# Forgetting attention on one core: TensorE takes two units of keys at a time

**Profile.** One profiled execution on the slowest core, in us unless ns is written; L12 is line 12 of the kernel. 1 busy time (PEld: TensorE's weight loads), 2 busy tenths in 40 slices (PEclk: granted clock), 3 DMA queues, 4 the chain that ended last, 5 costly groups with the idle time before them and its releaser, 6 DMA issues. The chain is left out here.

```text
span 3346.0 us, 44733 instructions
## 1 busy us (share of the span) xinstructions
PE 3055.3 (91%) x16452; PEld 2201.3 (66%) x16452; DVE 1543.9 (46%) x3622; ACT 998.1 (30%) x1596; POOL 750.4 (22%) x427
## 2 busy tenths in 40 slices
PE   6589999998799977999979999889999999998799
PEld 2378887886577856888868888744444445443567
DVE  1632222211677638431127621076676766772433
ACT  0411222211555644210263221024443333433100
POOL 1300000000000002000002000147766766777000
PEclk7688999998899988999859998879999999998899
DMA  9421112212466524111022211242133213301874
GB/s 341 168 77 70 51 73 82 74 46 110 147 214 196 163 100 160 73 70 48 32 98 96 77 71 38 76 120 85 42 103 106 87 40 96 106 30 44 270 238 127
DMA packets 265609, 355.09 MB, mean 106 GB/s; under 512 B 24028, under 2 KB 156124, under 8 KB 265361
## 3 DMA queue, kind: packets, MB, share of 16 engines
q1 hardware_dynamic: 263044, 344.10, 31.1%
q0 software_dynamic: 2304, 8.39, 0.7%
q10 hardware_dynamic: 72, 0.07, 0.0%
HBM read 250.15 MB, written 102.10 MB: 105 GB/s over the span
## 5 line engine op out<-in xcount | busy, mean ns | idle before, releaser
L2185 POOL TENSOR_TENSOR at_p_sum<-at_p_sum,at_p 128x1024 f32<-128x1024 f32 (+3 forms) x264 | 541.1, 2049 | 95.6 <-ACT at_p L2041 84.1
L2041 ACT ACTIVATE at_p<-psum 128x1024 f32<-128x1024 f32 (+1 forms) x320 | 286.9, 897 | 515.0 <-PE psum L1881 512.5
L2087 DVE CUSTOM_DVE_ANT_0 psum<-psum,at_f_wide 128x512 f32<-128x512 f32 (+3 forms) x640 | 376.6, 630 | 0.3 <-issue 0.3
L1961 PE MATMUL psum<-at_p,at_v 128*64 128x512 f32 (+3 forms) x1280 | 306.2, 557 | 0.1
L637 PE MATMUL psum<-kv_w_hi,kv_h_hi 128*128 128x512 f32 (+1 forms) x640 | 245.0, 383 | 17.4 <-DVE kv_h_lo L543 17.4
L638 PE MATMUL psum<-kv_w_lo,kv_h_hi 128*128 128x512 f32 (+1 forms) x640 | 245.0, 383 | 0.0
L639 PE MATMUL psum<-kv_w_hi,kv_h_lo 128*128 128x512 f32 (+1 forms) x640 | 244.8, 383 | 0.0
L974 POOL TENSOR_TENSOR kv_hs_lo<-kv_stage,kv_hs_hi 128x64 fp32r<-128x64 f32 x1 | 0.3, 319 | 1077.7 <-ACT kv_hs_hi L725 1077.7
L637 PE MATMUL psum<-gla_w_hi,gla_h_hi 128*128 128x512 f32 x512 | 201.2, 393 | 0.0
L638 PE MATMUL psum<-gla_w_lo,gla_h_hi 128*128 128x512 f32 x512 | 200.2, 391 | 0.0
L639 PE MATMUL psum<-gla_w_hi,gla_h_lo 128*128 128x512 f32 x512 | 199.9, 390 | 0.0
(11 more groups left out here) (442 smaller groups left out, 6523.1 us busy)
## 6 DMA issues: line engine op xcount, KB each, us to landing
mod_w<-in_ada_w SPq DMA_DIRECT2D x12, 2048.0 KB, 18.3
at_f_wide<-F SPq DMA_DIRECT2D x32, 512.0 KB, 6.0
at_page<-in_cache_k SPq DMA_DIRECT2D x32, 512.0 KB, 3.5
gla_w_raw<-in_gla_w_in SPq DMA_DIRECT2D x6, 2048.0 KB, 8.3
mod_w<-in_kv_ada_w SPq DMA_DIRECT2D x4, 2048.0 KB, 9.9
v_gla<-gla_stage SPq DMA_DIRECT2D x32, 256.0 KB, 2.0
sg_gla<-gla_stage SPq DMA_DIRECT2D x32, 256.0 KB, 2.0
gl_sg<-sg_gla SPq DMA_DIRECT2D x16, 512.0 KB, 4.2
```

What stands on the lines that cost most here:

```text
L1961: mm = pe.matmul(bank_o[half[a], skip:NB], v[u][:, i, half[a]], p_tile[e % PT][:, a, skip:NB], start=(i == 0), stop=(i == R * G + R - 1), ...
L2041: act.activation(p_tile[e % PT][:, :, skip:NB], pair_of(bank_st[e % 2])[:, :, skip:NB], ACT.Exp)\
L2087: op = dve.tensor_tensor_reduce(pair_of(at(n))[:, a, 0:w], pair_of(at(n))[:, a, 0:w], f_wide[:, a, c * NB:c * NB + w], 1.0, -3.0e38, ALU.s ...
L2185: pool.tensor_tensor(p_sum[s][:, :, skip:NB], p_sum[s][:, :, skip:NB], p_tile[e % PT][:, :, skip:NB], ALU.add).then_inc(p_added, 1)
```

**Old kernel.**

| what | value |
|---|---|
| time, median of 3 runs | 3346.74 us (3343.22 to 3355.38) |
| profiled execution, its own time | 3347.65 us |
| span of the profile | 3346.0 us |
| granted TensorE clock, mean of the span | 0.92 |
| PE busy, whole span | 3055.3 us (91%) |
| 2400 to 2600 us: PE, DVE, ACT, POOL busy of 200 us | 189.66, 138.51, 78.25, 140.46 us |
| granted clock in 2400 to 2600 us | 0.98 |
| exponential (ACT, L2041), mean of 320 | 897 ns |

**Task.**

```python
s = jnp.einsum('bhqd,bkhd->bhqk', q_blk, k_all)
s = s + fq_blk.transpose(0, 2, 1)[..., None] - f_k[:, :, None, :]
s = jnp.where((kpos[None, :] <= qpos[:, None])[None, None], s, -jnp.inf)
p = jax.nn.softmax(s, axis=-1)
return jnp.einsum('bhqk,bkhd->bqhd', p, v_all)
```

**Change tried.** TensorE's loop takes the units in pairs. It waits once, for the exponential of the unit just ahead of the pair, then does the masks of both units' logits, the maxima of the first slot, the logits of both units, the maxima of the second slot, the turning operation of the first slot, the value products of the two units of the last pair, and the turning operation of the second slot. The lists of ScalarE, VectorE, GpSimd and the queues stay as they are.

```diff
--- before.py
+++ after.py
@@ -1936,7 +1936,7 @@
                         pe.wait_ge(f_loaded, 32 * h + 32)
                     if i == 0:
                         pe.wait_ge(m_stored, 64 * (NG * h + G) + 64 + 64)
-                    pe.wait_ge(p_ready, UN * h + e + 1)
+                    pe.wait_ge(p_ready, UN * h + e + 2)
 
                 def logits(j, u, e):
                     G, i = exp_units[e]
@@ -1974,33 +1974,45 @@
                     if kind == "spread":
                         spread_out(j, u, base, a, n)
 
-                def unit(j, u, e):
-
-                    slot = slots_of(j, u)[e]
-                    maxes = [(whose(who, j, u), t, c, n) for who, kind, t, c, n in slot if kind == "max"]
-                    if e < UN:
-                        G, i = exp_units[e]
-                        logits_wait(j, u, e)
-                        if i >= R * G:
-                            masks(bank_st[e % 2], (i - R * G) * P, g.hide_kq)
-                    for at, t, c, n in maxes:
-                        if c == t // R:
+                def logits_masks(j, u, e):
+                    G, i = exp_units[e]
+                    if i >= R * G:
+                        masks(bank_st[e % 2], (i - R * G) * P, g.hide_kq)
+
+                def maxima_of_slot(j, u, e):
+                    for who, kind, t, c, n in slots_of(j, u)[e]:
+                        if kind == "max":
+                            at = whose(who, j, u)
                             max_wait(*at, t, c, n)
-                            masks(bank_max, t % R * P, g.hide_qk)
-                    for at, t, c, n in maxes:
-                        if c != t // R:
-                            max_wait(*at, t, c, n)
-                        maxima(*at, t, c)
-                    if e < UN:
-                        logits(j, u, e)
-                    for who, kind, a, b, n in slot:
+                            if c == t // R:
+                                masks(bank_max, t % R * P, g.hide_qk)
+                            maxima(*at, t, c)
+
+                def turn_of_slot(j, u, e):
+                    for who, kind, a, b, n in slots_of(j, u)[e]:
                         turn_op(*whose(who, j, u), before(j, u), kind, a, b, n)
+
+                def two_units(j, u, e):
+
+                    logits_wait(j, u, e)
+                    for x in (e, e + 1):
+                        logits_masks(j, u, x)
+                    maxima_of_slot(j, u, e)
+                    for x in (e, e + 1):
+                        logits(j, u, x)
+                    maxima_of_slot(j, u, e + 1)
+                    turn_of_slot(j, u, e)
                     if e:
-                        weigh_v(j, u, e - 1)
+                        for x in (e - 2, e - 1):
+                            weigh_v(j, u, x)
+                    turn_of_slot(j, u, e + 1)
 
                 def step(j, u):
-                    for e in range(UN + 1):
-                        unit(j, u, e)
+                    for e in range(0, UN, 2):
+                        two_units(j, u, e)
+                    turn_of_slot(j, u, UN)
+                    for x in (UN - 2, UN - 1):
+                        weigh_v(j, u, x)
 
                 pe.sem_inc(p_used, PT)
                 for who, kind, a, b, n in first_slots:
```

**Effect.** New time over old: 1.0265, so slower.

The changed kernel takes 3435.27 us (median of 4 runs, 3433.64 to 3440.66) against 3346.49 us (4 runs as well), a ratio of 1.0265 with a 95% interval of 1.0251 to 1.0278: 89 us slower.

The account below looks back on a forecast made before the run. The prediction took nearly always busy TensorE, its own order and its waits, to set the attention stage's time. It summed 3347 - 40 (turns) + 16 (masks) + 27 (copies) + 40 (VectorE) = 3390 us, predicting 3388, between 3330 and 3440.

Parts of the forecast that it names:

- Fewer turns between 64-row and 128-row products: TensorE, attention stage: changes of product form made once for two units, saving 0.2 to 0.3 us for 160 pairs, say 40.
- ten masks a step: TensorE: masks ahead of maxima in ten odd slots of forty cost two more 0.1 us turns, 80 times, 16 us.
- the 24 forecast as net: TensorE: 40 us gained by fewer turns, less 16 us lost to masks between 64-row products.
- The copies at the block ends: ScalarE's finished-block copy waits for later value products, delaying the second exponential TensorE needs; 24 to 30 us in eight steps.
- VectorE in slot order with one buffer of maxima: 0.5 us new waiting for about fifteen slots with turns a step, 60 us, perhaps 20 replacing waits of today.
- The sum, 3390 us: Whole kernel: 3347 less 40 for turns, plus 16 masks, 27 copies and 40 VectorE.
- the likeliest case, 3388: Whole kernel: predicted 3388 us, between 3330 and 3440; chance of slower 0.68, within half a per cent 0.14.
- The strongest way to the other side: VectorE's extra work fits gaps, copies hide; only gain less masks left, 3320 us; chance of faster overall 0.18.

**Why the direction was right and the size too small.**

The main cause of the 89 us is that TensorE waits for VectorE's reduction of the maxima: such waits rose from 22 to 91 us, and with a reduction of 128 columns alone the same change costs 25 us instead of 89. Second comes the copy of a finished block on ScalarE, which now delays the second exponential of a pair: 37 us of waits, and 25 us of time came back when the copy alone was put behind that exponential. Third, TensorE's clock stood at the lower level, 1.2 instead of 2.4 GHz, for 78 us of the eight steps instead of 24, which by estimate costs another 24 us. Against the three stand some 36 us that the pairs save. Point by point:

- Fewer turns between 64-row and 128-row products, 32 to 48 us, less 16 us for ten masks a step that now stand between 64-row products: the saving holds, the price of the masks does not. A full pair takes 4.53 us against two times 2.37, that is 0.21 us saved, and with VectorE's reduction narrowed and the copy moved the pairs stood level with single units although they waited 34 us more. A mask adds 0.24 us ahead of second maxima (0.98 us with it, 0.74 without, from the last logits to the sums) and added 0.22 before (1.57 against 1.35, from the value products to the first logits): 0.02 more, not 0.2, which is some 2 us and not 16. The Trainium skill, page "TensorEngine Tiling (Array Packing)", section "Key Properties", says that changing the tiling mode drains TensorE; the trace agrees in kind: in the kernel before, the step from the last logits into the value products took 0.33 us and the first pair behind them 0.34, where the pitch is 0.23. In the changed kernel 101 us of added waits and 24 us for the clock, less the 89 measured, leave some 36 us saved, near the 38 of the narrow kernels and above the 24 forecast as net.
- The copies at the block ends, 24 to 30 us: right in mechanism, and in size by time: 25 us came back with the copy moved, and 29 us under the narrow reduction (3330.84 less 3301.56). The waits were 37 us: 32 at the three block ends of a step that the forecast meant, and 5 in the second pair of a step, which stayed with the copy moved.
- VectorE in slot order with one buffer of maxima, 60 us less 20 that replace old waits: this is the step that failed, by its size. The net was put at 40 us; measured were 69 us of added waits, and 63 us of time by the narrow reduction. Waits did arise in fifteen slots a step, as many as forecast, with 0.8 us instead of 0.5, but the agreement in number is in part luck: the prediction counted slots with turning work and took every pair for a full one. It overlooked the diagonal pairs: where the logits are 256 and 128 columns wide, only about 1 us of TensorE's work lies between the two maxima of a pair, while VectorE needs 1.45 us for the first after it has cleared its earlier work. These four slots of forty waited 36 us; with the second maxima moved between the value products there, 30 us of the time came back. The largest single slot, with 13.9 us, is another: there VectorE does a product for the samples' cached pages between two reductions, in one such place for 3.13 us. The prediction did not count that work either, and no run moved it.
- TensorE's clock: the sum has no term for it, and this step failed with the one before. The prediction took every added wait at its own length; in the steps the lower level also rose from 24 to 78 us, about 24 us of time by estimate. It went back to 38 us when the second maxima of the short pairs were moved, and to 3 us with the narrow reduction and the late copy. No run changed the clock by itself, so its 24 us stay an estimate.
- The sum, 3390 us, and the likeliest case, 3388: the sum has a loss of 43 us (the forecast 41), and 89 were measured. Of the 46 between, some 29 us are VectorE's term (69 of waits against 40), 10 the copies' (37 against 27) and 24 the clock, less 12 for the gain net of masks (36 against 24) and 5 for the shorter wait for the row of maxima. These parts come from the one profiled execution of each kernel, which differ by 93 us, so they hold to a few us.
- The strongest way to the other side, that VectorE's extra work fits into the gaps and the copies hide, for 3320 us: no run showed such a gain over single units. With VectorE reducing 128 columns only and the copy behind the second exponential, the pairs came to 3301.6 us against 3305.4 of single units with the same reduction, still waiting 34 us more than these; with the full reduction and the two mends tried (that copy, and the second maxima of the short pairs between the value products) they still took 3387 us.

**What to carry to other kernels.**

Grouping like instructions on a nearly full engine saves its changes of form, here 0.21 us a pair, but it also moves the points at which other engines get their work from even to uneven distances. With a single buffer between two engines, find the shortest stretch between two hand-overs in the new order, not the mean, and hold it against the consumer's time with its other work in its own order. Read the granted clock beside the waits: here 101 us of added waits came with 54 us more at half the clock. Before taking work in pairs, move the consumer's list along: the copy that stood between two exponentials had to go behind the second.

**What the runs showed of the hardware that was not expected.**

A copy on VectorE that has not changed became nearly three times as long: the spreading of the shares, 128x512 from SBUF to SBUF, took 461 ns in the mean before,

```profile
...
L2122 DVE COPY at_spread<-at_share 128x512 f32<-128x512 f32 x32 | 14.8, 461 | 1.1
...
```

and 1316 ns after. In the kernel before, the copy falls between two additions of GpSimd; GpSimd's timeline

```profile
...
2445.48 2.37 POOL L2185 TENSOR_TENSOR at_p_sum<-at_p_sum,at_p 128x1024 f32<-128x1024 f32 x1
2448.32 2.38 POOL L2185 TENSOR_TENSOR at_p_sum<-at_p_sum,at_p 128x1024 f32<-128x1024 f32 x1 [0.47 <-ACT at_p L2041]
...
```

and VectorE's:

```profile
...
2447.92 0.43 DVE L2122 COPY at_spread<-at_share 128x512 f32<-128x512 f32 x1
...
```

In the changed kernel it falls into one. GpSimd (two additions in one line):

```profile
...
2481.23 4.82 POOL L2197 TENSOR_TENSOR at_p_sum<-at_p_sum,at_p 128x1024 f32<-128x1024 f32 x2 [0.21 <-ACT at_p L2053]
...
```

VectorE:

```profile
...
2484.57 1.77 DVE L2134 COPY at_spread<-at_share 128x512 f32<-128x512 f32 x1
2486.26 0.14 DVE L2097 COPY at_max_seen<-one 128x1 f32<-128x1 f32 x1
...
```

The copy starts while GpSimd adds and ends 0.29 us after it, and VectorE comes to the maxima some 1.3 us later than with a copy of 0.43 us. The Trainium skill, page "SBUF — State Buffer", section "Who interferes with whom", says that a copy in a 2-port mode and GpSimd take a shared pair of ports by exclusive lock, the later one blocking until the other's instruction is over; these rows agree, though that this copy runs in such a mode is not seen in them. It lengthened VectorE's work by 27 us over 32 copies (42.1 less 14.8). How much of that reached the end was not tried; the slots of maxima behind these copies at which TensorE waited at all (9 and 29) hold 16 of its 91 us. With VectorE reducing 128 columns only and the copy of a finished block moved, the copies were still that long (1313 ns) and the pairs stood level with single units, so the long copies alone do not make the loss.
